# Long convolution's taps redistributed over the schedule, its norm two blocks later, head buffers cleared once

### What does this kernel compute?

```python
proj = jnp.einsum("bld,dc->blc", a, w_in)                       # 7184 columns
qkv = jax.nn.silu(_causal_dwconv(qkv_pad, conv_qkv_w))          # 4 taps
q = _l2norm(q) * (GDN_DK ** -0.5);  k = _l2norm(k)              # the "norm roots"
o, s_new = _gated_delta_chunked(q, k, v, beta, g, s0)
...
u = glu_in[..., :CONF_CH] * jax.nn.sigmoid(glu_in[..., CONF_CH:])
cv = _causal_dwconv(u_pad, conf_dw_w) + conf_dw_b               # 31 taps
cv = jax.nn.silu(_layernorm(cv, conf_ln_g, conf_ln_b))
branch_b = jnp.einsum("blc,cd->bld", cv, w_conf_out)
...                                                             # gates, top-4-of-32 MoE, per-layer inputs
```

### What does the change do?

Up to third 95 the taps come at one in a third instead of four in three thirds, and from third 96 on at two in a third; what falls due in the seven thirds without taps is made up afterwards at no more than two in a third, as before. The last of the 128 tap steps moves from third 142 to third 146, and the norm starts at block 50 (third 150) instead of block 48. The norm roots move from the first buffer on to the fifth, so that they lie over QKT, kd and the beginning of vb. GpSimd clears DT and the block of Dm for the first two pairs only, and for the later pairs its wait for the pair before goes with the clears.

```diff
-CONF_ROWS, TAILS, CONF_END = 22, 51, 48
+CONF_ROWS, TAILS, CONF_END = 22, 51, 50
-TAPS_FROM = 14
+TAPS_FROM, TAPS_DENSE_FROM = 14, 96
...
     for x in range(3 * TAPS_FROM, 3 * CONF_END):
-        due += 4
+        due += 3 if x < TAPS_DENSE_FROM else 6
         taps[x] = min(due // 3, 2) if x not in busy else 0
         due -= 3 * taps[x]
...
-            nstd = carve(base, at, 4, T)
+            nstd = carve(base, at + 4 * 512, 4, T)
...
                     tell(g_.tensor_tensor(kbg[:], kb[:], eg[:], ALU.mult), "kbg_ready")
-                    if g >= 2:
-                        wait_drained(pool, f"o.{g - 2}")
-                    tell(g_.memset(DT[:], 0.0))
-                    tell(g_.memset(Dm[0:32, :, 32:64], 0.0))
+                    if g < 2:
+                        tell(g_.memset(DT[:], 0.0))
+                        tell(g_.memset(Dm[0:32, :, 32:64], 0.0))
                     tell(g_.tensor_tensor(qg[:], qkvT[:, 6 * g:6 * g + 2, :], eg[:], ALU.mult), "kbg_ready")
```

### Where does the old version spend its time?

The page is one execution under the profiler, slowest core; times in us unless marked ns, Lnnn a source line. Parts: engine busy times, 40 slices in busy tenths (PEclk is TensorE's granted clock), DMA queues, the critical chain, the costliest instruction groups (busy, mean ns, idle before and its releaser), DMA issues.

```text
span 1423.0 us, 21274 instructions
## 1 busy us (share of the span) xinstructions
PE 1331.9 (94%) x8377; PEld 750.6 (53%) x8377; DVE 456.7 (32%) x1075; ACT 283.5 (20%) x609; POOL 27.9 (2%) x68
## 2 busy tenths in 40 slices
PE   8999899999999999999989889898898989989987
PEld 6877676778885443543433425334243443535455
DVE  3666868662235120220211202112020220202224
ACT  4645453534022100100100001000010000101024
POOL 3000000000000000000000000000000000000000
PEclk9999999999999999999999999999999999999999
DMA  7425244554868999999999999999999999999941
GB/s 219 138 90 154 91 125 148 152 209 126 323 217 351 402 420 422 420 421 420 422 420 420 421 422 421 421 421 421 421 421 421 420 415 420 421 422 421 419 154 31
DMA packets 123131, 463.23 MB, mean 326 GB/s; under 512 B 11141, under 2 KB 70046, under 8 KB 75310
## 3 DMA queue, kind: packets, MB, share of 16 engines
q1 hardware_dynamic: 106837, 452.99, 79.8%
q10 hardware_dynamic: 16193, 8.84, 2.2%
HBM read 455.78 MB, written 6.68 MB: 325 GB/s over the span
## 4 chain that ended last, share of the span: by engine, by line
PE 63%; DMA 15%; SPq 11%; DVE 5%; issue 3%; ACT 2%; ACTq 0%; POOL 0%; DVEq 0%; POOLq 0%
PE bank L1213 16%; PE bank L1260 12%; DMA ring<-in_w_gate_up 12%; SPq L622 11%; PE bank L1020 10%; PE bank L1152 5%; PE bank L1281 4%; PE bank L1067 3%; PE bank L1101 2%; PE bank L1335 2%; DMA late<-in_w_gate_up 2%; DMA dedicated<-in_w_gate_up 2%; PE bank L1199 1%; DVE lent L2010 1%; PE bank L1238 1%
## 5 line engine op out<-in xcount | busy, mean ns | idle before, releaser
L1213 PE MATMUL bank<-ring,lent 128*64 128x512 f32 (+1 forms) x1832 | 379.1, 595 | 44.1 <-DMA ring<-in_w_gate_up 44.1
L1213 PEld LDWEIGHTS bank<-ring,lent 128*64 128x64 f32 (+1 forms) x1832 | 121.8, 131 | 275.7 <-issue 275.2
L1020 PE MATMUL bank<-lent,ring 128*128 128x264 f32 x896 | 229.0, 397 | 5.1 <-DVE big L2030 1.6
L1260 PE MATMUL bank<-ring,lent 128*64 128x512 f32 (+1 forms) x928 | 184.3, 595 | 0.0
L1020 PEld LDWEIGHTS bank<-lent,ring 128*128 128x128 f32 x896 | 161.7, 191 | 40.4 <-issue 10.2
L2182 DVE TENSOR_SCALAR big<-bank 128x512 f32<-128x512 f32 x32 | 20.6, 686 | 409.2 <-PE bank L1213 409.2
L1260 PEld LDWEIGHTS bank<-ring,lent 128*64 128x64 f32 (+1 forms) x928 | 56.4, 129 | 106.8 <-issue 101.3
L1692 ACT ACTIVATE big<-big 128x512 f32<-128x512 f32 x32 | 19.5, 630 | 468.0 <-DVE big L2182 468.0
L1152 PEld LDWEIGHTS bank<-st,big 88*128 88x128 f32 x768 | 87.0, 192 | 13.6 <-issue 12.2
L1152 PE MATMUL bank<-st,big 88*128 88x128 f32 x768 | 90.3, 277 | 0.6 <-ACT pair_space L1689 0.5
L2200 DVE TENSOR_TENSOR xT<-xT,bank 128x264 f32<-128x264 f32 x128 | 55.0, 429 | 101.8 <-PE bank L1281 100.3
(11 more groups left out here) (436 smaller groups left out, 1352.3 us busy)
## 6 DMA issues: line engine op xcount, KB each, us to landing
ring<-in_w_gate_up SPq DMA_DIRECT2D x205, 1024.0 KB, 21.8
ring<-in_w_down SPq DMA_DIRECT2D x100, 1024.0 KB, 23.5
ring<-in_w_in SPq DMA_DIRECT2D x28, 1024.0 KB, 5.6
dedicated<-in_w_gate_up SPq DMA_DIRECT2D x13, 1024.0 KB, 23.8
dedicated<-in_w_down SPq DMA_DIRECT2D x9, 1024.0 KB, 24.1
late<-in_w_gate_up SPq DMA_DIRECT2D x8, 1024.0 KB, 23.0
outputs<-in_w_gate_up SPq DMA_DIRECT2D x7, 1024.0 KB, 26.4
lent<-in_w_gate_up SPq DMA_DIRECT2D x7, 1024.0 KB, 23.6
```

The source lines that it names most:

```text
L1020: last = mm(b[:, 0:T], w[:, k, o:o + P], aT[:, k, :], start=k == 0, stop=k == KD - 1)
L1213: last = mm(bank[t][lo:hi, :], x_slots[:, c, lo:hi], w, start=False, stop=c == KD - 1)
L1260: last = mm(bank[4 + t][lo:hi, :], hT[:, m, lo:hi], w, start=m == 0, stop=m == KD - 1)
```

### What were the times without the change?

| | value |
|---|---|
| median of 3 runs | 1425.36 us |
| the profiled execution's own time | 1425.09 us |
| its span in the profile | 1423.0 us |
| TensorE (PE) busy | 1331.9 us, 94% |
| VectorE (DVE) busy | 456.7 us, 32% |
| ScalarE (ACT) busy | 283.5 us, 20% |
| GpSimd (POOL) busy | 27.9 us, 2% |
| 136 to 206 us (second head pair): PE, DVE busy | 63.30, 55.80 of 70 us |
| 206 to 276 us (third head pair): PE, DVE busy | 64.88, 52.10 of 70 us |
| 276 to 306 us: PE, DVE busy | 28.62, 21.65 of 30 us |
| 306 to 350 us: PE, DVE busy | 44.00, 18.30 of 44 us |

### What did the forecast say?

TensorE was taken to bound the stage of the change, with only its idle time able to change. About 2.2 us gained against 1.8 us lost gave -0.4 us: 1425.0 us, between 1420.0 and 1429.5.

### Did it help?

Change in run time: +0.16%.

The changed kernel takes 1428.11 us (median of 20 runs, 1425.25 to 1430.95) against 1425.6 us for the kernel before (20 runs): 2.5 us more, a ratio of 1.0016 with a 95% interval of 1.0009 to 1.0023. Its profiled execution has a span of 1426.3 us, 3.3 us more than that of before.

What follows compares the result with a forecast made beforehand.

Steps and rivals of the forecast that it cites:

- GpSimd's part: The clear at 217.40, 0.53 us on GpSimd and off the path: dropping it was to save nothing.
- the gaps of 3.31 us and 1.46 us: TensorE's gaps at 158.32 and 230.85, just behind the thirds without taps, were to stay, as backlog still runs two taps a third.
- the wait of 0.78 us in the second pair: TensorE's wait at 177.55, its chain running back through taps on VectorE, was to go as thirds 79 to 95 thin.
- 0.7 us more of waits passed on by ScalarE: In the thinned stretch from about third 79 to 95, perhaps 0.7 us of such waits was to go.
- the wait of 0.74 us before the mean: The norm's wait at 302.72 was to go, since its start moves six thirds and the last tap four.
- the denser taps: Thirds 119 to 130 take some eight taps more, 0.51 us each; TensorE was to wait about 1.1 us at L1916.
- the strongest way to a slower time: GpSimd's back-to-back products lose 1.05 us in each of two pairs; with denser taps, 1430 us; chance of over 0.3% slower 0.22.
- The other half of that way: Denser taps stalling the fourth pair by 3 us more, part of the way to 1430 us.
- The step that failed: The sample steps, now between later steps of the fourth pair, were to cost an estimated 0.7 us.

### Why was the prediction wrong?

The main cause of the 2.5 us is where the four sample steps of the long convolution landed. They take 1.36 us each on VectorE, and the change moved them from thirds 141 and 142 to thirds 145 and 146, in front of the step ad3 of the fourth head pair (L1900 on VectorE), whose result TensorE waits for at once (L848). They opened a gap of 1.34 us on TensorE at 310.45 us, in a stretch from 306 to 350 us where TensorE had not been idle before. With these steps moved to thirds 129 and 130 in the changed kernel, where VectorE was waiting for ScalarE anyway, the gap was gone and the time was that of the kernel before within the interval (ratio 0.9999, 0.999 to 1.0008). With these steps moved late in the kernel before, beside the later norm, the gap came at 1.35 us and the time rose (ratio 1.0015, 1.0003 to 1.0028), while the later norm alone had not made the kernel slower (ratio 0.999, 0.9981 to 0.9999).

The size has two parts. Without a fall of the clock, TensorE took 112.28 us from 282 us to the first L1101, an output product behind this stage, instead of 110.64 us, 1.64 us more. In two of the four profiles with this gap the granted clock fell behind it, and the same way took 113.85 us, 3.2 us more than before. If it falls in every other execution, an estimate from these four, the mean is 1.64 + 0.5 x 1.57 = 2.4 us, close to the 2.5 us measured; how often it fell in this stretch of the timed runs was not recorded. Both profiles with the fall are of the whole change, and the two without it lack GpSimd's part, so whether that part matters for the fall is open.

The prediction was 1425.0 us: 0.4 us faster, from 2.2 us gained and 1.8 us lost. The measured 1428.11 us lies inside its range of 1420.0 to 1429.5 us, but on the other side of the kernel before. Point by point:

- That the gaps of 3.31 us and 1.46 us, just behind the thirds without taps, would stay: right. They are 3.28 and 1.49 us after.
- That the thinner taps would remove the wait of 0.78 us in the second pair: right, it is gone in all four profiles with the thinner taps. The time is not gained in all of them: from the matmuls behind the gap of 3.3 us to the L870 matmuls near 202 us, TensorE took 44.22 us before and 43.40 us in the first profile of the changed kernel, but 44.22 to 44.58 us in the other three, where the clock fell for longer behind the gap of 3.3 us. Whether the thinner taps lengthen that fall is not shown. That 0.7 us more of waits passed on by ScalarE would go: wrong. The two largest waits in the timeline there, 1.38 and 1.62 us near 202 and 213 us, are the same to a hundredth.
- That the later norm would remove the wait of 0.74 us before the mean: right. But the norm's later steps meet the last steps of the fourth pair and bring 0.35 and 0.18 us of new gaps, which the sum left out. With the norm alone moved, the way from 282 us to L1101 took 110.86 us against 110.64 us.
- That the denser taps would cost 1.1 us in the third pair: about right. TensorE was 0.92 us ahead of the kernel before at 238 us and level with it at 272 us; the gaps in between that the timeline lists are 0.29 and 0.25 us. So in this profile thinner and denser taps cancelled each other.
- That GpSimd's part would save nothing: right. That its two products back to back could hold up VectorE, given as the strongest way to a slower time: the delay came in the third pair (the mask went from 0.69 to 1.68 us), but it fell into a pause of VectorE, and with GpSimd's part alone the time did not move (ratio 1.0, 0.9991 to 1.0009). The other half of that way, denser taps stalling the fourth pair by 3 us, named the right pair but not the cause: with the taps of before and the sample steps late, the gap was the same.
- The step that failed: that the sample steps, falling between later steps of the fourth pair, would cost 0.7 us, an estimate given without figures behind it. The gap alone was 1.34 us, and the fall of the clock that can follow, 1.57 us, was not in the sum at all. The gap could have been worked out from the kernel before: 5.4 us of VectorE work meets there two thirds in which TensorE works about 1.9 us each (308.22 to 310.11 us in its timeline), and the excess, an estimated 1.6 us, has no place to go once a step that TensorE needs stands right behind it.

### What carries over to other kernels?

When work is spread anew over a fixed schedule, follow the largest pieces to their new neighbours, not only the number of pieces: 124 small taps moved and cancelled out, while four pieces of 1.36 us decided the time. Such a piece belongs where its engine waits for another anyway; here a pause of 5.55 us was free 30 us earlier. And a gap in an engine that was full until then can cost more than its length: in two of four profiles the granted clock fell behind the gap of 1.34 us, and 1.57 us more were lost.

### What did the runs show of the hardware?

- The same gap costs different amounts in different executions. Four profiles have a gap of 1.34 or 1.35 us at the same matmul; in two the granted clock then fell (0.72 and 0.75 over six microseconds, 1.57 us lost), in two it stayed at 1.00. Around the gap of 3.3 us in the second pair it varied as well: in one profile of the changed kernel it fell to 0.95 and then 0.62 over the 4 us stretches from 156 us, in the other to 0.74, 0.50 and 0.90 from the same point, and in the kernel before with late sample steps it did not fall there at all. A mean of 0.50 over 4 us is the lower of the two levels, 1.2 GHz. What decides between these was not found.
- A shorter gap can be followed by a fall too. In the kernel before the clock stayed at 1.00 behind the gap of 3.31 us and fell behind the gap of 0.78 us at 177.55 us; six of the projection's matmuls then took 3.01 us instead of 1.60 us (first the stretch with PE busy, weight loads, DVE, ACT and POOL busy, granted clock, DMA share and GB/s; then the matmuls):

```profile
180.00:184.00 4.00, 4.00 (x17) 2.56 (x15) 3.77 (x7) 0.85 (x3) 0.00 (x0) 0.57 0.37 103
```

```profile
181.03 3.01 PE L1020 MATMUL bank<-lent,ring 128*128 128x264 f32 x6
```

- The executions of one kernel spread over several microseconds, 1425.25 to 1430.95 us for the changed kernel and 1422.98 to 1427.35 us for the one before, and in the changed kernel the longer ones had the lower mean clock. Its 20 times stand in three groups: six from 1425.25 to 1425.94 us with a granted clock of 0.995 over the run, ten from 1427.93 to 1428.36 us with 0.992 to 0.994, four from 1429.86 to 1430.95 us with 0.991 or 0.992. So a difference of 1.6 us between two single profiles says little of the median.
- A VectorE operation with two inputs from SBUF that runs while GpSimd multiplies two tensors of 128x528 takes about 1 us longer (1.68 instead of 0.69 us for 128x512), and clearing a tensor of 128x512 in between (0.53 us) had kept the second product out of its way.
